# A hybrid trunk whose first 128 tokens run ahead through attention and routing, with new staging of the gates

### Which function is being tuned?

```python
h = rmsnorm(x, norm1_g[l])
proj = h @ w_in[l]
u_z, u_xbc, u_dt, q_sb, k_sb, v_sb, q_mem = jnp.split(proj, split_pts, axis=-1)
# y_ssd: Mamba-2 scan; y_mem: cross-attention into 256 memory tokens; y_sb: stick-breaking attention, per 128 queries:
z = jnp.einsum("bhqd,bhkd->bhqk", qb, kp).astype(jnp.float32) * scale
strict = jnp.arange(end)[None, :] < jnp.arange(start, end)[:, None]
log_keep = jnp.where(strict, jax.nn.log_sigmoid(-z), 0.0)
suffix = lax.cumsum(log_keep, axis=3, reverse=True) - log_keep
w = jnp.where(strict, jnp.exp(jax.nn.log_sigmoid(z) + suffix), 0.0)
# behind the mixers
x = x + jnp.concatenate([y_ssd, y_sb, y_mem], axis=-1) @ w_out[l]
h = rmsnorm(x, norm2_g[l])
# PEER
q = (hf @ wq).reshape(t, PEER_HEADS, 2, PEER_DKEY // 2)
scores = jnp.einsum("thcd,hcnd->thcn", q, keys).astype(jnp.float32)
s_top, i_top = lax.top_k(scores, PEER_TOPK)
cand = s_top[:, :, 0, :, None] + s_top[:, :, 1, None, :]
cand_idx = i_top[:, :, 0, :, None] * PEER_NKEYS + i_top[:, :, 1, None, :]
best, pos = lax.top_k(cand.reshape(t, PEER_HEADS, PEER_TOPK * PEER_TOPK), PEER_TOPK)
eidx = jnp.take_along_axis(cand_idx.reshape(t, PEER_HEADS, PEER_TOPK * PEER_TOPK), pos, axis=-1)
gates = jax.nn.softmax(best, axis=-1)
act = jax.nn.gelu(jnp.einsum("thkd,td->thk", u_tab[ib], xb).astype(jnp.float32), approximate=False)
out = jnp.einsum("thk,thkd->td", gb * act, v_tab[ib])
```

### What was edited?

The first 128 tokens leave the common stick-breaking stage: their attention runs among the steps of the mixers (`stick0`), and their output projection, norm, queries, key scores and route run beside the stick-breaking of the other 384 tokens (`beside_route0` says what VectorE does between the steps of that route). The kept sums of stick-breaking, products with a triangle of ones in fp32, become two passes in fp32r over a high and a low part of the operand. Gates are staged 32 tokens at a time in two buffers, and the gates in memory are ordered by the second key, the chunk of tokens, the first key and the token; they are read back for four blocks at once. The second selection runs over the 50 pairs of ranks (a, b) with (a + 1)(b + 1) at most 16, in place of all 256. The gathered rows get 8 buffers in place of 4 and index straight from the list of experts; the split parts of u get 4 buffers in place of 2. All tiles are placed by hand in SBUF.

```diff
-R = [(0, 2), (2, 8), (12, 17), (21, 25)]
-R_SCORES = [0, 5, 14, None]
-R_SOFTMAX = [1, 6, 15, 23]
-H = [(8, 12), (17, 21), (25, 29)]
-H_STEPS = [16 // (b - a) for a, b in H]
 PASSES = NK // 4
-LAST_U = [0, 3, 8, 13, 20, PASSES]
-PIECES = 16
-SB_AT = (0, 512, 1024, 896)
-SB_N = 1280
-STEPS = [("ssd", 0, 0), ("mem", 0, 0), ("mem", 0, 1), ("ssd", 0, 1), ("mem", 0, 2), ("mem", 0, 3), ("mem", 0, 4),
-         ("ssd", 0, 2), ("mem", 1, 0), ("mem", 1, 1), ("ssd", 0, 3), ("mem", 1, 2), ("mem", 1, 3), ("mem", 1, 4)]
+UR = 8
+ROUTE_AT = [0, 0, 36, 72]
+ROUTE_U, ROUTE_DOTS = 18, 14
+HOT_AT = [20, 56, 92]
+REST_AT = 108
+EARLY_DOTS = 16
+TICKS = 44
+PAIR_AT = [sum(TOPK // (b + 1) for b in range(a)) for a in range(TOPK)]
+PAIRS = PAIR_AT[-1] + 1
+SOFT_TICK = 33
+AHEAD = 2
+CHUNK_T = 32
+CPT = P // CHUNK_T
+CHUNKS_G = TD // CHUNK_T
...
+LAST_U = [0, 4, 8, 14, 20, PASSES]
+SB_N = 1152
+SB_DIAG = (512, 896, 384)
+STEPS = [("ssd", 0, 0), ("mem", 0, 0), ("sb", 0, 0), ("mem", 0, 1), ("ssd", 0, 1), ("sb", 1, 0), ("mem", 0, 2), ("mem", 0, 3),
+         ("sb", 2, 0), ("mem", 0, 4), ("ssd", 0, 2), ("mem", 1, 0), ("sb", 3, 0), ("mem", 1, 1), ("ssd", 0, 3), ("mem", 1, 2),
+         ("mem", 1, 3), ("mem", 1, 4)]
+SB_JOBS = [["z0A", "z0B"], ["k0A", "k0B"], ["v0t"], ["s0"]]
...
-    gates_d = nc.dram_tensor("gates_scratch", [NK, P, TD], F32).ap()
+    gates_d = nc.dram_tensor("gates_scratch", [P, CHUNKS_G, NK, CHUNK_T], F32).ap()
...
+            def store_gates(c):
+                e = c % 2
+                sp.wait_ge(s["g_free"], 4 * (c + 1) + 2)
+                sp.dma_start(gates_d[:, c, :, :], stage[e][:]).then_inc(gate_stored[e], 16)
...
+            def load_g(e, g):
+                sp.dma_start(gring[:, e], gates_d[:, :, bass.ds(4 * g, 4), :]).then_inc(g_in[e], 16)
+            chunk_at = {HOT_AT[c // CPT] + 4 * (c % CPT) + 3: c for c in range(CHUNKS_G)}
...
+            def gather(table, n, used, at):
+                k = n % UR
+                if n >= UR:
+                    pool.wait_ge(row_in[k], 16 * (n // UR))
+                    pool.wait_ge(s[used], at)
+                g.indirect_dma_start(urow[k], None, table, bass.IndirectOffsetOnAxis(eidx[:, n % HK:n % HK + 1], 0)).then_inc(row_in[k], 16)
             pool.wait_ge(s["eidx_ready"], 1)
-            for k in range(4):
-                gather(u_d, k, k, 0, None, True)
-            with pool.Fori(1, HK // 4) as q:
-                for k in range(4):
-                    gather(u_d, k, 4 * q + k, q, "dot_ready", False)
-            pool.wait_ge(s["dot_ready"], HK)
+            pool.wait_ge(s["ymix_sb"], SC)
+            for j in range(UR - 1):
+                gather(u_d, j, "dot_ready", 0)
+            pool.wait_ge(s["h2row_ready"], NT)
+            for j in range(UR - 1, HK):
+                gather(u_d, j, "dot_ready", j - UR + 1)
             v_rows = v_d.rearrange("i e d -> (i e) d")
-            with pool.Fori(0, HK // 4) as q:
-                for k in range(4):
-                    gather(v_rows, k, 4 * q + k, HK // 4 + q, "vrow_free", False)
+            for j in range(UR):
+                k = j % UR
+                pool.wait_ge(row_in[k], 16 * (HK // UR + j // UR))
+                pool.wait_ge(s["dot_ready"], HK - UR + j + 1)
+                g.indirect_dma_start(urow[k], None, v_rows, bass.IndirectOffsetOnAxis(eidx[:, j:j + 1], 0)).then_inc(row_in[k], 16)
+            for j in range(UR, HK):
+                gather(v_rows, HK + j, "vrow_free", j - UR + 5)
...
+            def stick0(k):
+                if k == 0:
+                    oA, oB = job("z0A"), job("z0B")
+                    freed(pe, "k2")
+                    for e in range(2):
+                        r_ = slice(HD * e, HD * (e + 1))
+                        for c in range(3):
+                            h = 2 * c + e
+                            o = oA[:, h * P:(h + 1) * P] if h < 4 else oB[:, (h - 4) * P:(h - 3) * P]
+                            last = mm(o, kT[r_, c, 0:P], qT[r_, c, 0:P])
+                            if e and c == 1:
+                                done(last, "z0A")
+                        if e == 0:
+                            other_rows(last)
+                    done(last, "z0B")
+                elif k == 1:
+                    pe.wait_ge(s["mask0_ready"], 1)
+                    flat = lk0[:].rearrange("p h l -> p (h l)")
+                    o = job("k0A")
+                    done(mm(o, from_on[:], flat[:, 0:4 * P]), "k0A")
+                    o = job("k0B")
+                    done(mm(o[:, 0:2 * P], from_on[:], flat[:, 4 * P:]), "k0B")
+                elif k == 2:
+                    pe.wait_ge(s["mask0_ready"], 2)
+                    o = job("v0t")
+                    for h in range(SB_H):
+                        e, c = h % 2, h // 2
+                        last = mm(o[HD * e:HD * (e + 1), c * P:(c + 1) * P], vrow[:, 0, HD * h:HD * (h + 1)], wt0[:, h, :])
+                    done(last, "v0t")
+                else:
+                    pe.wait_ge(s["stick0_act"], 5)
+                    o = job("s0")
+                    for c in range(SC):
+                        last = mm(o[:, 0:P], ones[:], lk0[:, 3 + c, :], c == 0, c == SC - 1)
+                    done(last, "s0")
...
+                pe.wait_ge(s["nklo_ready"], h + 1)
                 if h:
                     pe.wait_ge(s["arg_ready"], h)
-                for j in range(NT):
-                    for i in range(j, NT):
-                        last = mm(sbk[:, SB_AT[j] + (i - j) * P:SB_AT[j] + T - j * P],
-                                  (from_on if i == j else ones)[:], nk[:, h % 2, SB_AT[i]:SB_AT[i] + T - i * P],
-                                  i == j, i == NT - 1)
-                last.then_inc(s["kept_full"], 1)
+                hi, lo = nkhi[:, h % 2, :], nklo[:, h % 2, :]
+                def twice(a, n, which, b, first, last):
+                    mm(sbk[:, a:a + n], which[:], hi[:, b:b + n], first, False)
+                    return mm(sbk[:, a:a + n], which[:], lo[:, b:b + n], False, last)
+                twice(0, 384, from_onr, 0, True, False)
+                twice(0, 384, onesr, 512, False, False)
+                twice(128, 256, onesr, 896, False, False)
+                twice(256, 128, onesr, 384, False, True)
+                twice(384, 128, from_onr, 384, True, True)
+                twice(512, 384, from_onr, 512, True, False)
+                twice(640, 256, onesr, 896, False, False)
+                twice(768, 128, onesr, 384, False, True)
+                twice(896, 128, from_onr, 896, True, True)
+                twice(1024, 128, from_onr, 1024, True, False)
+                twice(1024, 128, onesr, 384, False, True).then_inc(s["kept_full"], 1)
...
+            scores(0)
+            project0(0)
+            scores(1)
+            project0(1)
+            kept(0)
+            turn0(0)
+            scores(2)
+            turn0(1)
+            queries0(0)
+            kept(1)
+            queries0(1)
+            values(0)
+            key_scores0(0)
+            scores(3)
+            key_scores0(1)
+            kept(2)
+            key_scores0(2)
+            values(1)
+            key_scores0(3)
+            scores(4)
+            kept(3)
+            values(2)
+            scores(5)
+            kept(4)
+            values(3)
+            kept(5)
+            values(4)
             pe.wait_ge(s["z_read"], SB_H)
...
+                a, h = ROUTE_AT[t], HOT_AT[t - 1]
                 if t < NT - 1:
-                    ups(a, R_SCORES[t])
+                    ups(a, h - 4)
                     key_scores(t + 1)
-                    a = R_SCORES[t]
-                if t:
-                    ups(a, b - 1)
-                    turned(t - 1)
-                    a = b - 1
-                ups(a, b)
-                if t:
-                    a, b = H[t - 1]
-                    pe.wait_ge(s["sco_ready"], 4 * min(t + 2, NT))
-                    per = H_STEPS[t - 1] // 4
-                    with pe.Fori(a, b) as q:
-                        for k in range(4):
-                            for n in range(per * k, per * (k + 1)):
-                                gates(q, a, t - 1, n)
-                            up(k, 4 * q + k)
+                    ups(h - 4, h - 2)
+                else:
+                    ups(a, h - 2)
+                turned(t - 1)
+                up((h - 2) % 4, h - 2)
+                up((h - 1) % 4, h - 1)
+                pe.wait_ge(s["sco_ready"], 4 * min(t + 2, NT))
+                with pe.Fori(h // 4, h // 4 + 4) as q:
+                    for k in range(4):
+                        gates(t - 1, q, k)
+                        up(k, 4 * q + k)
+            ups(REST_AT, NK - 4)
...
+            def beside_route0(n):
+                if n == 2:
+                    not_kept(3)
+                elif n == 4:
+                    argument(2)
+                elif n == 6:
+                    lower_nk(3)
+                elif n == 8:
```

(191 more changed lines are left out.)

972 lines of the change are left out of this document (459 added, 513 removed).

### What did one profiled run look like?

One profiled execution on the slowest core, in us unless ns is written; L12 is line 12 of the kernel. 1 busy time (PEld: TensorE's weight loads), 2 busy tenths in 40 slices (PEclk: granted clock), 3 DMA queues, 4 the chain that ended last, 5 costly groups with the idle time before them and its releaser, 6 DMA issues.

```text
span 1755.3 us, 26062 instructions
## 1 busy us (share of the span) xinstructions
PE 1598.4 (91%) x7931; PEld 1352.1 (77%) x7931; DVE 1218.9 (69%) x2080; ACT 660.7 (38%) x1039; POOL 506.8 (29%) x612
## 2 busy tenths in 40 slices
PE   8999889899898998888987798866999999999998
PEld 4877445369887898878987688866888888888886
DVE  4403523118999877998779967756887878888885
ACT  2103445114433365433563246622333333333332
POOL 4542002000042311223211221244653433444340
PEclk9899789999999999999998999998999999999999
DMA  5222040011497755998558895599999999999995
GB/s 205 72 72 92 6 156 1 0 60 49 122 297 226 232 192 176 293 303 270 179 187 241 255 322 186 187 371 331 371 396 339 342 335 344 352 361 353 354 349 207
DMA packets 187082, 402.98 MB, mean 230 GB/s; under 512 B 16272, under 2 KB 114576, under 8 KB 186512
## 3 DMA queue, kind: packets, MB, share of 16 engines
q1 hardware_dynamic: 150160, 268.02, 44.9%
q0 software_dynamic: 36864, 134.23, 21.8%
HBM read 347.67 MB, written 54.53 MB: 229 GB/s over the span
## 4 chain that ended last, share of the span: by engine, by line
PE 35%; DVE 25%; issue 7%; ACT 6%; DMA 2%; SPq 1%; ACTq 1%; DVEq 1%; POOL 0%; POOLq 0%
PE psum L972 30%; DVE ulo L1534 5%; PE psum L534 5%; DVE urow L1539 4%; DVE hotB L1645 3%; ACT uhi L1212 2%; ACT hotB L1239 2%; SPq L359 1%; DVE cand L1610 1%; DVE cand L1613 1%; ACT stage L1248 1%; DVE routed L1616 1%; DMA urow<-in_u,idx 1%; DVE h2row L1539 1%; DVE itop L1579 1%
## 5 line engine op out<-in xcount | busy, mean ns | idle before, releaser
L534 PE MATMUL psum<-hhi,uhi 128*128 128x384 f32 x1024 | 358.9, 351 | 37.6 <-ACT uhi L1212 37.6
L534 PE MATMUL psum<-hlo,uhi 128*128 128x384 f32 x1024 | 352.6, 344 | 0.0
L1309 ACT ACTIVATE vhi<-vraw 128x1024 fp32r<-128x1024 f32 x128 | 136.0, 1062 | 305.1 <-PE psum L972 298.7
L534 PE MATMUL psum<-hhi,ulo 128*128 128x384 f32 x1024 | 207.1, 344 | 44.8 <-DVE ulo L1534 44.5
L1534 DVE TENSOR_TENSOR ulo<-h2T,uhi 128x1024 fp32r<-128x1024 f32 x128 | 156.8, 1225 | 122.6 <-ACT uhi L1212 117.0
L972 PE MATMUL psum<-vhi,wlo 128*128 128x512 f32 x768 | 236.5, 389 | 0.0
L972 PE MATMUL psum<-vlo,whi 128*128 128x512 f32 x768 | 236.4, 389 | 0.0
L972 PE MATMUL psum<-vhi,whi 128*128 128x512 f32 x768 | 236.4, 389 | 0.0
L534 PEld LDWEIGHTS psum<-hhi,uhi 128*128 128x128 f32 x1024 | 201.1, 196 | 42.6 <-ACT uhi L1212 42.5
L534 PEld LDWEIGHTS psum<-hhi,ulo 128*128 128x128 f32 x1024 | 179.9, 190 | 57.9 <-DVE ulo L1534 57.7
L516 POOL DMA_INDIRECT urow<-in_u,idx x96 | 106.9, 1113 | 391.9 <-DVE urow L1539 377.1
(11 more groups left out here) (258 smaller groups left out, 2269.6 us busy)
## 6 DMA issues: line engine op xcount, KB each, us to landing
h2T<-in_uT SPq DMA_DIRECT2D x128, 512.0 KB
vraw<-in_v SPq DMA_DIRECT2D x128, 512.0 KB
acts_scratch<-act_s SPq DMA_DIRECT2D x128, 192.0 KB
gring<-gates_scratch SPq DMA_DIRECT2D x128, 192.0 KB
aring<-acts_scratch SPq DMA_DIRECT2D x128, 192.0 KB
gates_scratch<-wring SPq DMA_DIRECT2D x24, 512.0 KB
gates_scratch<-stage SPq DMA_DIRECT2D x24, 512.0 KB
wring<-in_chunks SPq DMA_DIRECT2D x23, 512.0 KB, 4.0
```

Source lines behind the costliest of these rows:

```text
L534: return nc.tensor.matmul(out, lhsT, rhs, start=start, stop=stop)
L1309: a_(vhi[:, k, :], vraw[:, k, :], ACT.Copy).then_inc(s["vhi_ready"], 1)
```

### How fast was the old version?

| | |
|---|---|
| median of 3 runs | 1761.22 us (1755.71 to 1762.46) |
| profiled execution | 1756.99 us, span 1755.3 us |
| PE busy | 1598.4 us (91%) |
| VectorE (DVE) busy | 1218.9 us (69%) |
| ScalarE (ACT) busy | 660.7 us (38%) |
| GpSimd (POOL) busy | 506.8 us (29%) |
| memory traffic | 402.98 MB, mean 230 GB/s |

### Faster or slower?

The kernel now needs 5.7% less time.

The changed kernel takes 1661.27 us (median of 4 runs, 1658.41 to 1662.47) against 1761.84 us for the kernel before: a ratio of 0.9433, with a 95% interval of 0.9408 to 0.9459, so about 100 us less. The profiled executions differ by 96 us in span (1755.3 and 1659.1 us).

The account below looks back on a forecast made before the run. It took VectorE to bound the route stretches and TensorE the last stage. From 1761 us it took 70 (first table) and 35 (start), added 5 (gate pieces), giving 1661, and leaned to 1655 us, range 1610 to 1710.

Parts of the forecast that it names:

- the route stretches: Walk over the first table, 76 blocks outside the one-hot steps: 4.6 us each, 350 us, with VectorE the limit beside routes.
- the start of the walk: Stages ahead of the first table's walk: start 35 us earlier, from cheaper kept sums and a hidden first route.
- cheaper kept sums: Kept sums of stick-breaking: two split passes in place of four-pass products save about 20 us of all of them.
- hiding the first route beside stick-breaking: Start: route 0 hides there, but VectorE has some 85 us of work and 6 us of TensorE work moves into mixers.
- the pace beside the one-hot steps: Walk over the first table, 48 blocks beside one-hot steps: 6.86 us each, 329 us.
- the sum: Whole kernel: 1761 - 70 - 35 + 5 = 1661 us, leaned a little lower to 1655 us.
- Gates read back in pieces of 512 B: Last stage, DMA 96% busy: finer gate pieces, 512 B for 1536 B, give back about 5 us.
- The strongest way to a slower kernel: Finer gate pieces make DMA limit the last stage, walk starts no earlier: about 1790 us; chance of slower 0.04.

### Why the time was right and two of its terms were not

**The cause of the gain.** The kernel became 100 us faster (ratio 0.9433) because TensorE stopped waiting in the walk over the first expert table: its 123 blocks took 632.6 us in place of 759.8, and from the first activation of the walk to the last stage TensorE stood idle 19 of 644 us in place of 113 of 766. With the second selection over 256 pairs, the two-buffer ring for the split table and the old order of ScalarE's work (weighing the one-hot columns ahead of staging the gates) put back together, the kernel took 1751.65 us (ratio 0.9928, 0.9894 to 0.9961), so these three hold 87 of the 100 us. One by one: selection over 256 pairs in place of 50 costs 44 us; the ring and the order cost 52 us together. The order alone cost nothing (1658.26 us), the ring alone 22 us by the ratios (0.9559 against 0.9433), with a wide interval. The rest of the change was not taken apart: with these three put back the walk still took 39 us less than in the kernel before (720.7 us in one execution), and a start of the walk 34 us later used that up. Gates stored 32 tokens at a time may have spared the last blocks their queue: the kernel before became 18 us faster when seven eighths of its gate stores were left out. That run bounds what the spread of the stores could give; the spread by itself was not tried.

**Right in size, in part by another cause: the route stretches.** The prediction said that VectorE bounds the blocks beside the routes, and that lighter routes and evenly spread work would bring the 75 or so blocks outside the one-hot steps to 4.6 us each. They took 352.4 us for 75, 4.70 us each, where the kernel before took 446.0 us. VectorE's load does count: with the selection over 256 pairs the three routes took 41 us longer. But with two buffers for the split table, VectorE's work unchanged, they took 25 us longer too, and the prediction gave the deeper ring no part in this term.

**Wrong: the start of the walk.** The prediction took it 35 us earlier, with 20 us of that from cheaper kept sums and the rest from hiding the first route beside stick-breaking. It came later: the first block's high part was made at 462.3 us in place of 441.1. The term counted TensorE's time in a stage that other engines bound, and counted it too high. Over the six heads the kept sums took TensorE 22.9 us in place of 29.5, so 6.6 us less and not 20: most heads took 3.1 us in place of 4.6 (the kernel before summed over 512 tokens and the changed one over 384). And the stage waited for a chain of ScalarE and VectorE, to which the split added 6.9 us of ScalarE and 8.1 us of VectorE; TensorE waited 10.3 us for it. With the kept sums back in fp32 they took TensorE 30.9 us and ended at 354.1 us in place of 354.9, so the cheaper product bought no time. That kernel took 1655.47 us, 7 us less than with the split passes; in the profiled executions the difference lies in a lower clock within the walk, so that the split cost these 7 us is not shown. The Trainium skill, FP8 and Floating Point Precision, TensorE Precision Notes, says that true fp32 takes four passes through the array. An estimate from that, half the time for two passes, is more than this trace shows, 3.1 us in place of 4.6.

The other part of the term was the route. Beside stick-breaking it put VectorE at 31 of 50 us, and TensorE worked 33 of 50 us at a granted clock of 0.67; within the kept sums of the kernel before it was 48 of 50 us at 0.95. With the route taken out again TensorE worked 39 of 50 us at 0.83 and the split of the hidden state was done 18 us earlier, at 403.5 us, where the kernel before had 401.9. The route then stood in front of the walk, and the kernel took 1668.52 us. So hiding the route was worth about 7 us, with intervals that just overlap, where the prediction had 15.

**Wrong: the pace beside the one-hot steps.** The prediction took 6.86 us per block, from one pair of blocks in the middle, for the kernel before and for the changed one alike: 329 us for 48 blocks. Over the whole stretches the kernel before needed 6.49 to 6.57 us a block (314 us), and the changed kernel 5.84 (280 us), so the term was 49 us too long. The waits behind most of the step from 314 to 280 us could be read beforehand: in the kernel before the gate products waited for ScalarE's staging, 9.4 us in one stretch of 94. The prediction took the pace as fixed and did not ask what TensorE waited for.

**Right by chance: the sum.** The prediction gave the stage of the first table a gain of 70 us; from the first activation to the last stage it was 123 us (643.5 us in place of 766.1), and 49 us of the 53 between them are the one-hot pace. Against that stands a start that was 60 us worse than said: the first activation came 25 us later, not 35 earlier. The time of 1655 us predicted against 1661 measured is worth less than it looks.

**Right: the last stage.** Gates read back in pieces of 512 B in place of 1536 B were taken to cost 5 us. The stage took 543.3 us in place of 541.8, with the DMA engines 98% busy at 347 GB/s in place of 96% at 345. The pieces do cost the DMA engines time: between 1300 and 1500 us of the changed kernel a packet of 512 B took 29.4 ns in the trace (17 bytes per ns) and one of 1536 B 68.5 ns (22 bytes per ns). The Trainium skill, DMA: Bandwidth & Descriptors, Specifications, gives 512 B as the smallest transfer that runs at line rate; by these packet times that does not quite hold here. The stage hardly shows it, since TensorE stayed busy throughout. The strongest way to a slower kernel, a last stage stretched by a fifth, did not come.

### What carries over to other kernels?

Where TensorE is nearly the limit, look at the small waits that remain beside it, and ask which other engine stands in a queue for which result: here a deeper ring of prepared operands or another order of two steps on ScalarE each removed the same wait, and testing them one at a time would have shown neither. Shortening an operation pays on the engine that the stage waits for: a cheaper product in a stage bound by a chain of ScalarE and VectorE bought no time, and its split had to be made by the engines of that chain. Work hidden beside another stage still takes the engine it runs on, so count the crowding before the gain.

### What did the runs show of the hardware?

Gaps on TensorE can cost more than their length. Beside the third route, selection over 256 pairs in place of 50 gave VectorE 7 us more work; TensorE lost 10 us to gaps, the stretch became 18 us longer, and the granted clock over it was 0.92 in place of 1.00, that is, part of it ran at 1.2 GHz rather than 2.4. Not every gap has that price: beside the fourth route of the same kernel TensorE lost 11 us of 99, at a clock of 0.98. Nor has the same gap always the same price: a wait of 2.8 us near 538 us was followed by a clock of 0.50 from 545 to 555 us in the changed kernel and by 1.00 in the kernel with fp32 kept sums, and the stretch took 103.5 us in the one and 96.9 in the other. The Trainium skill, TensorE: Matmul & The Clock Gate, What's actually happening, describes the clock as throttled by default and released by activity; the trace agrees, 0.67 in the 50 us in which TensorE worked 33, and 1.00 in the 90 us in which it worked 89.94. The time of a kernel at that edge also scatters: with the two-buffer ring, four runs lay between 1673.66 and 1695.78 us, and the slower ones had the lower mean clock.
